# Stick-breaking projections from un-normalised H, with 1/rms applied to keys, values and queries, and their first strips inside the middle block

## The diff under test

Keys, values and queries are now computed from gain times H without 1/rms. The tiles of gain times H are made in the middle block, one after each result of the last down projection; the sum of squares is added on GpSimd, and TensorE makes one pair of products with ones of it. The strips of the first keys and values are multiplied in the middle block, the strips of the second are split there, and so are the first two query pieces. Two Ln table loads are placed earlier on ScalarE. In the stick-breaking block 1/rms multiplies the keys by an extra VectorE operation for each pair (`keys_scaled`), the values while they are taken from PSUM (`keep_turned`), and the queries by the scale of the copy that keeps them (`queries_kept`); for the last two, 1/rms is turned to token rows by TensorE (`turn_rstd`).

```diff
@@ -2839,7 +2839,8 @@
...
-def recent_middle(nc, m, tag, span, w_out, w1, w3, w2, next_norm, loaded, retired, loads_too=None):
+def recent_middle(nc, m, tag, span, w_out, w1, w3, w2, sb_in, query_pieces, query_places, q_loaded, loaded, retired,
+                  loads_too):
...
+    next_sq, next_total = [spare(0), spare(3)], spare(1)
...
@@ -2868,14 +2870,19 @@
         for i in range(nf):
             STRIPS += [("gate", c, f0 + i), ("up", c, f0 + i)]
         STRIPS += [("down", c, i) for i in range(KT)]
+    N_MIDDLE = len(STRIPS)
+    STRIPS += [("key", 0, 0), ("value", 0, 0)]
     N = len(STRIPS)
+    STRIPS += [("key", 1, 0), ("value", 1, 0)]
+    SPLIT = len(STRIPS)
     at_strip = {strip: s for s, strip in enumerate(STRIPS)}
     final = len(FFN_CHUNKS) - 1
...
-                if s >= SPLIT_SLOTS:
+                if s >= N:
+                    act.wait_ge(low, s - 3)
+                elif s >= SPLIT_SLOTS:
 
                     act.wait_ge(multiplied, s - SPLIT_SLOTS + 1)
-                nc.scalar.copy(pieces_hi[s % SPLIT_SLOTS][:, 0:depth(s)], landing[s % LANDINGS][:, 0:depth(s)]).then_inc(
-                    high, 1)
+                nc.scalar.copy(split_of(s)[0][:, 0:depth(s)], landing[s % LANDINGS][:, 0:depth(s)]).then_inc(high, 1)
 
             def output_high(k):
...
                                      scale=m.gains[:, 1, k:k + 1]).then_inc(xh, 1)
+
+            def logarithm_table():
+                nc.scalar.activation(log[:, 0:1], m.eps[:, 0:1], ACT.Ln)
 
             def root():
                 act.wait_ge(summed, KT)
@@ -2942,9 +2962,22 @@
                 act.wait_ge(drained, s + 1)
                 nc.scalar.copy(mh[:, in_chunk(f), cols], prod[f % 2]).then_inc(mhi, 1)
 
-            def tile_square(i):
+            def next_x_high(i):
+                if not i:
+                    act.wait_ge(multiplied, at_strip["up", final, sum(FFN_CHUNKS) - 1] + 1)
                 act.wait_ge(residual, KT * final + i + 1)
-                next_norm.square(act, i, i % 2)
+                nc.scalar.activation(m.XH[:, i, cols], m.H[:, i, cols], ACT.Copy,
+                                     scale=m.gains[:, 2, i:i + 1]).then_inc(next_xh, 1)
+
+            def next_square(i):
+                if i >= 3:
+                    act.wait_ge(next_summed, i - 2)
+                nc.scalar.activation(next_sq[i % 2] if i else next_total, m.H[:, i, cols], ACT.Square).then_inc(
+                    next_squared, 1)
+
+            def query_piece_high(k):
+                act.wait_ge(q_loaded, 16 * KT)
+                nc.scalar.copy(query_places[k][0], query_pieces[k]).then_inc(piece_high, 1)
 
             output_high(0)
...
-            for s in range(1, N + 1):
-                split_high(s + 2)
+            for s in range(1, N_MIDDLE + 1):
                 kind, c, i = STRIPS[s - 1]
+                last_down = kind == "down" and c == final and i == KT - 1
+                if s != KT + 1 and not last_down:
+                    split_high(s + 2)
                 if kind == "out":
                     x_high(i)
                     if i == KT - 1:
+                        split_high(KT + 3)
+                        logarithm_table()
                         root()
                 elif kind == "gate":
                     gate(i)
                 elif kind == "up":
                     hidden_high(i, s - 1)
                 elif c == final:
-                    tile_square(i)
+                    if not i:
+                        logarithm_table()
+                    next_x_high(i)
+                    next_square(i)
+                if last_down:
+                    split_high(s + 2)
+            split_high(N_MIDDLE + 3)
+            query_piece_high(0)
+            act.wait_ge(next_summed, KT - 1)
+            nc.scalar.copy(total_hi, next_total).then_inc(next_split, 1)
+            query_piece_high(1)
 
         @block.gpsimd
         def _(pool):
@@ -2980,14 +3027,20 @@
                     pool.wait_ge(summed, k + 1)
                 else:
                     pool.sem_inc(summed, 1)
+            for k in range(1, KT):
+                pool.wait_ge(next_squared, k + 1)
+                nc.gpsimd.tensor_tensor(next_total, next_total, next_sq[k % 2], ALU.add).then_inc(next_summed, 1)
+                pool.wait_ge(next_summed, k)
...
-            dve.sem_inc(next_norm.lo, 2)
+            def next_x_low(k):
+                dve.wait_ge(next_xh, k + 1)
+                nc.vector.scalar_tensor_tensor(out=m.XL[:, k, cols], in0=m.H[:, k, cols], scalar=m.gains[:, 2, k:k + 1],
+                                               in1=m.XH[:, k, cols].bitcast(F32), op0=ALU.mult,
+                                               op1=ALU.subtract).then_inc(next_xl, 1)
+
+            def query_piece_low(k):
+                dve.wait_ge(piece_high, k + 1)
+                nc.vector.tensor_tensor(query_places[k][1], query_pieces[k], query_places[k][0].bitcast(F32),
+                                        ALU.subtract).then_inc(piece_low, 1)
+
...
             for k in range(4, KT):
                 output_low(k)
             split_low(2)
-            for s in range(1, N + 1):
+            for s in range(1, N_MIDDLE + 1):
+                kind, c, i = STRIPS[s - 1]
+                last_down = kind == "down" and c == final and i == KT - 1
                 drain(s - 1)
-                split_low(s + 2)
-                kind, c, i = STRIPS[s - 1]
+                if s != KT + 1 and not last_down:
+                    split_low(s + 2)
                 if kind == "out":
                     x_low(i)
                     if i == KT - 1:
+                        split_low(KT + 3)
                         dve.wait_ge(total_split, 1)
                         nc.vector.tensor_tensor(total_lo, total, total_hi.bitcast(F32), ALU.subtract).then_inc(total_split, 1)
                 elif kind == "up":
                     hidden_low(i)
                 elif kind == "down" and c == final:
-                    next_norm.square_low(dve, i, i % 2)
+                    next_x_low(i)
+                if last_down:
+                    split_low(s + 2)
+            split_low(N_MIDDLE + 3)
+            query_piece_low(0)
+            dve.wait_ge(next_split, 1)
+            nc.vector.tensor_tensor(total_lo, next_total, total_hi.bitcast(F32), ALU.subtract).then_inc(next_split, 1)
+            query_piece_low(1)
 
         @block.tensor
         def _(pe):
             def ready(s):
                 pe.wait_ge(low, s + 1)
-                if s >= 6:
+                if s >= N_MIDDLE:
+                    pe.wait_ge(drained, N_MIDDLE - 1)
+                elif s >= 6:
 
                     pe.wait_ge(drained, s - 5)
 
             def tile_products(s, k, hi, lo):
-                whi, wlo = pieces_hi[s % SPLIT_SLOTS][:, k, :], pieces_lo[s % SPLIT_SLOTS][:, k, :]
+                whi, wlo = split_of(s)[0][:, k, :], split_of(s)[1][:, k, :]
                 for n_, (w, x) in enumerate(((whi, hi), (whi, lo), (wlo, hi))):
                     last = nc.tensor.matmul(bank(s), w, x[:, k, cols], start=(k == 0 and n_ == 0),
                                             stop=(k == depth(s) - 1 and n_ == 2))
                 return last
 
-            pe.sem_inc(next_norm.summed, 2)
             for s in range(KT):
                 ready(s)
...
             pe.wait_ge(xl, KT)
             for s in first_up:
                 tile_products(s, KT - 1, m.XH, m.XL).then_inc(multiplied, 1)
-            for s in range(KT + 3, N):
+            for s in range(KT + 3, N_MIDDLE):
                 kind, c, i = STRIPS[s]
                 down = kind == "down"
                 if down and not i:
...
-                if down and c == final and i:
-                    next_norm.sum(pe, i - 1, (i - 1) % 2, first=(i == 1))
-            next_norm.sum(pe, KT - 1, (KT - 1) % 2, last=True)
+            for s in range(N_MIDDLE, N):
+                ready(s)
+                for k in range(KT - 1):
+                    pe.wait_ge(next_xl, k + 1)
+                    tile_products(s, k, m.XH, m.XL)
+            pe.wait_ge(next_xl, KT)
+            for s in range(N_MIDDLE, N):
+                tile_products(s, KT - 1, m.XH, m.XL).then_inc(multiplied, 1)
+            pe.wait_ge(next_split, 2)
+            nc.tensor.matmul(m.PS[:, END_BANK_VALUES, 0:n], m.ones[:], total_hi, start=True, stop=False)
+            nc.tensor.matmul(m.PS[:, END_BANK_VALUES, 0:n], m.ones[:], total_lo, start=False, stop=True)
 
 
 STICK_BANK_TURN, STICK_BANK_VALUES = 6, 7
...
 
 
-def recent_stick_and_tail(nc, m, tag, span, norm, w_in, tail_w, final_gain, out, stored, strided, ring, q_loaded):
+def query_split_places(m, tag):
+
+    t = SEQ * 4
+    return [[m.at(f"lquery{part}{i}{tag}", m.big + a * t, [P, 2, HALF], F32R)[:] for part, a in enumerate(places)]
+            for i, places in enumerate(((16, 17), (15, 18), (10, 11), (12, 13)))]
...
     Y_HI, Y_LO, HID_HI, HID_LO = KT, KT + 2, KT + 4, KT + 10
...
```

(155 more changed lines are left out.)

6 lines of the change are left out of this document (3 added, 3 removed).

## The computation

```python
def _rmsnorm(x, g):
    xf = x.astype(jnp.float32)
    y = xf * lax.rsqrt(jnp.mean(xf * xf, axis=-1, keepdims=True) + RMS_EPS)
    return (y * g.astype(jnp.float32)).astype(x.dtype)

def _swiglu(h, w1, w3, w2):
    return (jax.nn.silu(h @ w1) * (h @ w3)) @ w2

def _stick_breaking_mixer(h, w_in, w_out):
    q, k, v = jnp.split(h @ w_in, 3, axis=-1)      # 16 heads of 64, q scaled by HEAD_DIM ** -0.5
    ...
    def step(c):                                   # one block of queries
        z = jnp.einsum('bhqd,bhkd->bhqk', qc, k, preferred_element_type=jnp.float32)
        log_1m_beta = jnp.where(before, -jax.nn.softplus(z), 0.0)
        suffix = lax.cumsum(log_1m_beta, axis=3, reverse=True) - log_1m_beta
        log_a = -jax.nn.softplus(-z) + suffix
        a = jnp.where(before, jnp.exp(log_a), 0.0)
        return jnp.einsum('bhqk,bhkd->bqhd', a.astype(v.dtype), v)
    ...
    return o @ w_out

def reference(x, ...):
    for i in range(DEPTH):                         # DEPTH = 2
        a = _rmsnorm(h, mix_norm_g[i])
        mix = _nsa_mixer(...) if i == 0 else _stick_breaking_mixer(...)
        h = h + mix
        h = h + _swiglu(_rmsnorm(h, ffn_norm_g[i]), ffn_w1[i], ffn_w3[i], ffn_w2[i])
    return _rmsnorm(h, final_norm_g)
```

## Baseline

| | before |
|---|---|
| median of 3 executions | 976.72 us (976.6 to 977.17) |
| profiled execution, its time | 977.67 us |
| profiled execution, span of its slowest core (core 1) | 976.1 us |
| spans of the eight cores | 971.1 to 976.1 us |
| TensorE busy (PE) | 879.7 us, 90% of the span |
| VectorE busy (DVE) | 658.1 us, 67% |
| ScalarE busy (ACT) | 534.3 us, 55% |
| GpSimd busy (POOL) | 206.8 us, 21% |
| mean granted TensorE clock of core 1 | 0.959 |

### One profiled run, no edit

One profiled execution on the slowest core, in us unless ns is written; L12 is line 12 of the kernel. 1 busy time (PEld: TensorE's weight loads), 2 busy tenths in 40 slices (PEclk: granted clock), 3 DMA queues, 4 the chain that ended last, 5 costly groups with the idle time before them and its releaser, 6 DMA issues. The chain is left out here.

```text
span 976.1 us, 14862 instructions; the slowest of 8 cores (971.1 to 976.1 us)
## 1 busy us (share of the span) xinstructions
PE 879.7 (90%) x5583; PEld 802.8 (82%) x5583; DVE 658.1 (67%) x1036; ACT 534.3 (55%) x895; POOL 206.8 (21%) x230
## 2 busy tenths in 40 slices
PE   4999999976989889899799999999976899899995
PEld 3888888975978779798799999999975799777774
DVE  5653533456898979887656555565467679688885
ACT  6442621344788787777545434433347556367674
POOL 4500000036484765743250000000000011100000
PEclk9999999985999999999899999999997899999998
DMA  8122331330000000000635578654402466379993
GB/s 256 34 66 75 99 116 44 115 98 1 1 8 2 1 9 2 1 2 1 196 128 164 160 217 248 185 157 161 114 1 87 125 207 195 100 216 314 314 311 119
DMA packets 44143, 113.46 MB, mean 116 GB/s; under 512 B 5652, under 2 KB 6200, under 8 KB 44064
## 3 DMA queue, kind: packets, MB, share of 16 engines
q1 hardware_dynamic: 42992, 110.74, 37.1%
q0 software_dynamic: 1072, 1.69, 0.8%
HBM read 111.89 MB, written 0.52 MB: 115 GB/s over the span
## 5 line engine op out<-in xcount | busy, mean ns | idle before, releaser
L147 PE MATMUL PS<-XH,WHI 128*128 128x512 f32 (+3 forms) x392 | 124.2, 357 | 25.0 <-DVE WLO L334 16.1
L147 PE MATMUL PS<-XL,WHI 128*128 128x512 f32 (+3 forms) x392 | 121.1, 349 | 0.0
L147 PE MATMUL PS<-XH,WLO 128*128 128x512 f32 (+3 forms) x392 | 120.9, 348 | 0.0
L329 ACT CAST WHI<-W 128x1024 fp32r<-128x1024 f32 (+1 forms) x45 | 46.5, 1036 | 119.1 <-PE PS L147 103.2
L147 PEld LDWEIGHTS PS<-XH,WHI 128*128 128x128 f32 (+1 forms) x392 | 74.4, 195 | 34.3 <-issue 12.7
L3068 PE MATMUL PS<-XH,XL 128*128 128x296 f32 x440 | 98.7, 299 | 0.0
L2415 ACT CAST rppr<-PS 128x384 fp32r<-128x384 f32 (+2 forms) x160 | 74.7, 485 | 36.5 <-PE PS L2771 34.4
L2638 DVE TENSOR_TENSOR rppr<-PS,rppr 128x384 fp32r<-128x384 f32 (+2 forms) x160 | 84.5, 558 | 13.8 <-ACT rppr L2415 13.0
L2626 DVE TENSOR_REDUCE rnmr<-PS 128x1 f32<-128x640 f32 (+3 forms) x80 | 76.7, 958 | 12.8 <-PE PS L2760 11.9
L147 PEld LDWEIGHTS PS<-XL,WHI 128*128 128x128 f32 (+1 forms) x392 | 75.1, 195 | 7.3
L147 PEld LDWEIGHTS PS<-XH,WLO 128*128 128x128 f32 (+1 forms) x392 | 74.8, 194 | 7.1
(11 more groups left out here) (417 smaller groups left out, 2336.5 us busy)
## 6 DMA issues: line engine op xcount, KB each, us to landing
lstridedr<-tail_w SPq DMA_DIRECT2D x69, 512.0 KB, 11.8
W<-nsa_in SPq DMA_DIRECT2D x20, 512.0 KB, 4.1
W<-w SPq DMA_DIRECT2D x20, 512.0 KB, 4.3
W<-sb_in SPq DMA_DIRECT2D x16, 512.0 KB, 5.0
mland2r<-w SPq DMA_DIRECT2D x10, 512.0 KB, 4.1
mland3r<-w SPq DMA_DIRECT2D x10, 512.0 KB, 4.1
mland4r<-w SPq DMA_DIRECT2D x10, 512.0 KB, 4.2
mland5r<-w SPq DMA_DIRECT2D x10, 512.0 KB, 4.4
```

The lines of the kernel that those rows point to most:

```text
L147: last = nc.tensor.matmul(out[:, span.psum(part)], w[:, k, :], x[:, k, part], start=(k == 0 and w is whi and x is xh), stop=(k == n - 1 an ...
L329: self.nc.scalar.copy(self.m.WHI[:, slot, 0:n, 0:cols], self.m.W32[:, slot, 0:n, 0:cols]).then_inc(self.high, 1)
```

## On the chip

Change in run time: -1.3%.

The changed kernel takes 961.75 us (median of 4 executions, 959.4 to 971.74) against 976.66 us for the kernel before; the ratio is 0.9869, with a 95% interval of 0.9829 to 0.9909. The profiled execution takes 961.35 us; its slowest core is now core 3 with a span of 959.4 us, the others have 954.0 to 958.5 us, and the mean granted clocks are 0.966 to 0.973.

What follows compares the result with a forecast made beforehand. TensorE was taken to set the time until the norm stops it. Query turns moving from 766.00 to near 752 plus about 1 us for a split gave 14 to 16 us, less 1 us in the loop: 962.5 us, range 957.5 to 968.

Steps and rivals of the forecast that it cites:

- The direction: Whole kernel: faster by over 0.2% at chance 0.95, within 0.2% 0.03, slower by over 0.2% 0.02.
- The boundary: Middle block's end: 48 products directly follow the last down strip, 6.6 us instead of 10.7; queries near 736, not 750.8.
- The middle block: Sum of squares there: fourteen of the sixteen products with ones go, about 2 us at 0.14 us spacing.
- The clock behind the idle time: Queries, about 11 us: a short idle time before them may leave the clock low, up to 2 us.
- The turn of 1/rms: Between queries and loop: adds under 1 us; turns of the queries come near 752 instead of 766.00.
- the split before the loop: One of two strip splits holding VectorE 2.36 us before the loop is already done, about 1 us more gained.
- The loop: Eight key multiplications of about 0.5 us on VectorE and dearer values copy mostly hide behind busy TensorE; 1 us off.
- The strongest way to the other side: Key scaling delays each pair 2 us or so, tail's weight transfers set the end; near 979 us; slower 0.02.
- the tail: After the loop: should only move earlier.

## Looking back

### Why the prediction was right, and where its steps were off

**The direction and the time.** The forecast was 962.5 us, 957.5 to 968; measured were 961.75 us against 976.66. The main cause of the 14.9 us: up to the first query product TensorE needs 18.3 us less, and 3.4 us of that are given back behind it. Of the 18.3 us, 10.8 lie at the boundary between the middle and the stick-breaking block, where 48 key and value products are now made in time in which TensorE would wait for other engines, and 7.5 inside the middle block.

**The boundary: right in kind, 2.0 us too large.** The argument was that 48 key and value products stood behind the norm's 1/rms, after a wait of 8.89 us and at a granted clock of 0.69, and could run at once if H is multiplied un-normalised. They do: the last down product to the first query product took 21.9 us before and takes 11.1 now (4.1 behind the 48 products and 7.0 for them, the last being 255.5 us of the middle block less the 248.5 that it took without them). What makes this a gain is where the products stand. With them put back behind the boundary, and 1/rms still off the path, TensorE waited 9.29 us, the clock fell to 0.66, and the kernel took 968.75 us: 7 us of the gain were gone, and 9.1 of the 10.8 us at this step. The end of the block hardly moved: in that run core 1's first product of the next block came 11.0 us after its last down product (729.93 against 718.9 us), and with the 48 products between them it comes 11.1 us after it. So the 48 products cost next to nothing where they are; ScalarE's and VectorE's splits set the end of the block. The forecast let the queries begin at 736 us instead of 750.8, and of these 14.8 us it gave 2 to the middle block, so 12.8 to this step; 10.8 were found. Most of the difference is the choice of the core: it was worked out on core 1, where this stage took 23.2 us before against a median of 21.9, and on that core 12.1 us were gained. Un-normalised H is what allows the products there; without them, it and the splits moved into the middle block took 1.6 us from the way to the queries and 0.9 us from the queries. How much it would give with the splits left in the next block was not tried.

**The middle block: a term mis-sized, 2 us forecast and 7.5 found.** The sum counted only the 14 products with ones that go, by their spacing of 0.14 us. Two more things were in the trace before. TensorE takes its work in order, so the first of those products, whose split square was not ready, held up the down projection behind it for 2.2 us. With nothing changed but the sum of the squares moved to GpSimd, the kernel before lost 4.6 us from its middle block and took 972.85 us instead of 976.17; 2.0 us of the 4.6 are the 14 products, 2.2 the wait, and 0.4 were not traced. And at the block's first norm, TensorE waited 3.3 us for a strip whose split stood behind the wait for 1/rms in the queues of ScalarE and VectorE; the change puts that split and an Ln table load ahead, the wait is 1.8 us, and on seven of eight cores the granted clock stays at 1.00 from 505 to 530 us, where it was 0.93 on all eight. With the old order of both put back the middle block took 2.8 us longer. 4.6 and 2.8 make 7.4 of the 7.5 us (the middle block without the 48 products took 248.5 us instead of 256.0). The prediction's text did not mention the second at all.

**The clock behind the idle time: named, but hardly summed.** The text said up to 2 us, the sum held under 1. The queries took 13.5 us instead of 11.6, as their first products ran at the lower of the two levels, 1.2 GHz against 2.4: core 1's granted clock was 0.80 over this stretch. It fell after a wait of 2.27 us for the sum of the squares. Filling that wait with 15 extra products, and changing nothing else, kept it at 1.00 and the queries at 11.4 us; the kernel took 958.78 us (955.43 to 961.09). The Trainium skill, page "TensorE: Matmul & The Clock Gate", Part 1, says that the gate follows how busy the engine has been recently: the run with the idle time filled agrees.

**The turn of 1/rms: right; the split before the loop: less than forecast.** Under 1 us was forecast for turning 1/rms to token rows, and 0.4 us measured. About 1 us was to come back since one of two splits before the loop is gone; with seven of the eight key scalings cut to one column the loop took 67.3 us against 67.9 before, so 0.6 us came back. That this is the split is argued, not shown.

**The loop: mis-sized.** One us was taken off for eight key multiplications of 0.5 us on VectorE and a dearer copy of the values, because TensorE is nearly always busy there. Seven of them alone cost 1.5 us (68.85 us with them, 67.32 without): they stand ahead of each pair's scan, and TensorE's products waited 2.2 us, in five waits, for the scan's results, where before they had no such wait in the list. The copy of the values was no dearer, 0.55 us with the scaling and 0.56 without. Together with the split the loop's net is +0.9 us, where the sum had about 0.

**The strongest way to the other side** had the loop slower by 2 us a pair and the tail's weight loads setting the end. The loop lost 0.9 us in eight pairs, and the tail kept its length, 127.5 and 127.6 us: it only moved.

So the direction was right by its mechanism, and the total came this close to the forecast by luck, as errors offset each other. The gain in the middle block was forecast 5.5 us too small; against it stand 2.0 us too much at the boundary, 1.5 us too little for the queries' clock and the turn (the sum left 0.8 us for both, 750.8 less 736 at the queries' start and 766 less 752 at their turns, and 2.3 were measured), 0.9 us too little in the loop, and 0.1 in the tail. Together they are 0.9 us before rounding; with the 14.0 of the sum they make the 14.9 measured.

### What to carry to other kernels

When work is moved ahead of a wait, ask first which engine ends the stage: products placed where TensorE waits for splits on other engines cost next to nothing (48 of them moved the end of this block by 0.1 us), and they also keep the clock up. Count the price of a small product on an in-order engine as its time and the wait of its operand, since everything behind it waits too. An operation put ahead of each iteration's chain on a second engine costs part of its length (here 1.5 us for seven of about 0.47 us each) even where the first engine is busy for 64.04 of 68.80 us, as TensorE was in this loop of core 1 before.

### What the runs showed of the hardware that was not expected

A GpSimd addition and a VectorE operation with two SBUF operands that began together delayed the VectorE operation. Core 1 after, VectorE's remainders of H (start us, us), then GpSimd's additions next to them:

```profile
715.50 0.52 DVE L3089 SCALAR_TENSOR_TENSOR XL<-H,gains,XH 128x296 fp32r<-128x296 f32 x1
...
718.09 1.16 DVE L3089 SCALAR_TENSOR_TENSOR XL<-H,gains,XH 128x296 fp32r<-128x296 f32 x1
```

```profile
715.77 0.93 POOL L3032 TENSOR_TENSOR mroomr<-mroomr 128x296 f32<-128x296 f32 x1 [1.39 <-ACT mroomr L2975]
718.10 0.82 POOL L3032 TENSOR_TENSOR mroomr<-mroomr 128x296 f32<-128x296 f32 x1 [1.39 <-ACT mroomr L2975]
```

The operation that began 0.27 us ahead of GpSimd's took 0.52 us, and GpSimd's 0.93; the one that began within 0.01 us of it took 1.16 us, and GpSimd's 0.82. The Trainium skill, page "SBUF — State Buffer", section "SBUF: two separate sides", says that VectorE with two SBUF inputs and GpSimd take turns at one pair of ports, each holding it for its whole instruction; the rows agree, the longer VectorE operation being about 0.52 us and 0.64 of GpSimd's 0.82. It cost the end nothing here, as TensorE had the strips to work on.

The same 1.5 us of idle time can be worth nearly twice that: between the wait of 3.3 us at the middle block's first norm and the one of 1.8 us lie 2.8 us of the block's length. The longer wait left a clock of 0.93 or less from 505 to 530 us on all eight cores of each of the three profiled kernels that have it; the shorter one left 1.00 on seven of eight in the changed kernel, and on 22 of 32 over the four profiled kernels that have it. Shorter waits lower the clock less often, then, but no run shows a length that is safe. At the end of the block the clock of core 1 fell to 0.50 behind a wait of 2.27 us and two short products, just as a second wait of 1.01 us began, and stayed low for the first half of the queries; with the first wait filled down to 0.20 us, the second alone left it at 1.00.
